# Odd layer of a streaming encoder: GpSimd's weight splits and bias fills cut into pieces of 256 columns, VectorE's low halves moved behind its selection work, ScalarE's copies of transposed weights moved ahead of its counts

## The chip, the cores and the metric

The kernel runs on one core of one Trainium2 chip. The metric is the device time of one execution in microseconds, from launch to end; the span is the part from the first to the last instruction in the profile. Lower is better.

## The reference, cut to what matters

One inference step of a two-layer encoder for 1056 tokens in fp32: 1024 of a prompt (8 tiles of 128 rows) and 32 of a sample (a ninth tile). The even layer runs two other attention mixers; each layer ends in a residual, a layer norm, a SwiGLU feed-forward net of width 2816 and a second layer norm. The change touches the mixer of the odd layer, which has two groups of heads:

- C: 8 heads of sliding-window attention with a sink logit (at most 256 keys for a tile of the prompt).
- D: 8 heads of attention over the 256 keys that an indexer picks for each query. The score of a key is a weighted sum of four relu'd dot products, and `lax.top_k(score, 256)` picks:

```python
dots = jnp.einsum('bqhe,bke->bqhk', q_idx, k_idx) * (D_IDX ** -0.5)
score = jnp.einsum('bqh,bqhk->bqk', w_idx * (H_IDX ** -0.5), jax.nn.relu(dots))
_, sel = lax.top_k(jnp.where(chunk_visible(q_pos, k_pos), score, NEG), n_sel)
```

The mixer's outputs go through one output projection.

## The kernel before

**Products.** A weight matrix is cut into units of 1024 x 128, which lie in SBUF as 128 x 1024. A unit is loaded by SyncE's queue into one of two slots of `w_raw`. GpSimd splits it into a rounded high half `w_hi` and the rest `w_lo` (in the odd layer `split`, lines 1024 and 1026: an add of zero and a subtract, each over 1024 columns). `w_split` counts the halves, 2 a unit; the load of unit n waits until unit n - 2 is split, TensorE's `ready` waits for unit n itself, and `split(u)` waits until TensorE has done the last job of unit u - 2 (`d_done`). A job is one unit times a chunk of up to 384 tokens: 8 blocks of three matmuls (lines 1126 to 1128).

**The odd layer, in stages.** Index scores: TensorE multiplies, ScalarE takes relu, VectorE sums four heads into `acc_s` (line 2568), between them the first jobs. Then 72 steps, one for each pair of a head pair and a tile: 36 of C, 36 of D. Then the output projection (24 jobs, units 11 to 18).

**The selection.** A threshold per query is found by 32 rounds of a bit search over `acc_s`, one in each of the steps 0 to 31. A round: VectorE's `select_update` waits until ScalarE's counts of the round before are in (`counted`), writes `enough` (L2148), the threshold and `trial` (L2153); then VectorE counts in four tiles (L2161) and ScalarE in three (`count_below`, L1675), both against `trial`. The steps 32 to 41 hold the last update and seven masks (`select_mask`, L2192 to L2201, and `select_exact`).

**A step n of C.** The order on each engine is written out by hand and held by semaphores:

- TensorE: scores of step n + 1 (L1471), transposes of the softmax weights of step n - 1 into one of two PSUM banks (L1492), a job in 18 of the 36 steps, side transposes (keys and values L1521, an output of a finished head pair L1536), the product with the values for step n - 2 (L1510).
- VectorE: `maxima(n)` (scores plus bias, L2454), `weights(n - 1)` (a reciprocal), `side(n - 1)` (the low half of an output, `oOTl`, L2495), `job_low` (low halves of D's keys `dKL` and queries `dQH`), the round.
- ScalarE: `exps(n)` (L2013), `count_below(n)`, `prob_rows(n - 1)` (the copy of the transposed weights from PSUM to `cProbT`, L2003, which frees the bank), `output_rows(n - 2)` (L2030, L2031; waits for the product with the values), `job_copy`, `job_high`, `side(n)` (rows of keys and values L1967, high half of an output `oOTh` L1989).

The two transposition banks are used in turn by `od_transpose_order`: a transpose waits until the one two places before it is evicted (`o_evicted`, `bank_free`). For an output the eviction is counted by VectorE's low half. A job waits until the job before it is copied out (`o_kt`, done by ScalarE's `job_copy`).

GpSimd's `fill_bias` spreads a head's far bias over 768 columns (D only, L1048) and sets the masked corners.

Of the kernel before, what the change touches and what calls it, by code (L numbers as in the profile page):

```python
# [18 lines left out]
F32 = mybir.dt.float32  # L19
# [3 lines left out]
ALU = mybir.AluOpType  # L23
ACT = mybir.ActivationFunctionType

P = 128
# [276 lines left out]
def build(nc, io):  # L303
    ctx = ExitStack()
    with ctx:
# [114 lines left out]
        def index_bank(e):  # L420
# [15 lines left out]
                 "e_zero", "e_bok", "e_pool", "e_kc", "e_kst", "e_vst", "e_ost", "e_old", "e_res", "lam_ld",  # L436
                 "o_scores", "o_soft", "o_exps", "o_sink", "o_rcp", "o_pv", "o_onorm", "o_mask",
                 "o_t", "o_tev0", "o_tev1", "o_lo", "o_y", "o_kt", "o_hi", "o_chi", "o_oth", "o_dve",
                 "o_zero", "o_bok", "o_pool", "o_kst", "o_ost", "o_old", "o_res",
                 *(f"o_cache{k}" for k in range(3)),  # L440
                 *(f"{n}{k}" for n in ("e_vc", "e_bld", "o_bld") for k in range(2))]
        S = {n: sem(n) for n in names}
# [453 lines left out]
        def _(pool):  # L896
# [114 lines left out]
            def odd_layer():  # L1011
                ln, d0 = At("LN1"), At("D0")
                steps = [0]

                def split(u):
                    n, slot = BASE["OD"]["units"] + u, o_unit_slot(u)
                    pool.wait_ge(w_loaded[slot], n // 2 * 32)
                    if u < 2:
                        pool.wait_ge(S["d_done"], d0("jobs", 6 if u == 0 else 9))
                    else:  # L1020
                        pool.wait_ge(S["d_done"], o_jobs({0: 6, 1: 5}.get(u - 2, 3 * (u - 1))))
                    pool.wait_ge(S["w_split"], n * 2)
                    raw = w_raw[:, slot, :]
                    pool.tensor_tensor(WH[slot][:, :], raw, zero[:, 0:1].to_broadcast([P, D_MODEL]), ALU.add).then_inc(S["w_split"], 1)  # L1024
                    pool.wait_ge(S["w_split"], n * 2 + 1)
                    pool.tensor_tensor(WL[slot][:, :], raw, WH[slot][:, :].bitcast(F32), ALU.subtract).then_inc(S["w_split"], 1)

                def settled(ins):
                    steps[0] += 1
# [9 lines left out]
                def fill_bias(q):  # L1039
                    kind = OD_KINDS[q]  # L1040
                    width = WINDOW[kind] * P
                    pool.wait_ge(S[f"o_bld{q % 2}"], 16 * P // BIAS_ROWS * MAPS * (q // 2 + 1))
                    for m in range(MAPS):
                        rows = o_bias(q, m)
                        if width > NEAR:
                            pool.wait_ge(S["o_pool"], steps[0])
                            far = rows[:, width - NEAR:width - NEAR + 1].to_broadcast([P, width - NEAR])
                            settled(pool.tensor_tensor(rows[:, 0:width - NEAR], zero[:, 0:1].to_broadcast([P, width - NEAR]), far, ALU.add))  # L1048
                        mask(rows[0:HD, width - HD:width], 0)
                        if kind == "C":  # L1050
                            mask(rows[HD:P, 0:HD], HD)
                            h = MAPS * q + m
                            pool.wait_ge(S["o_pool"], steps[0])
                            settled(pool.tensor_tensor(rows[:, width:width + 1], zero[:, 0:1], sinks[:, h:h + 1], ALU.add))
                    pool.wait_ge(S["o_pool"], steps[0])
                    pool.sem_inc(S["o_bok"], 1)
# [594 lines left out]
        def _(act):  # L1651
# [257 lines left out]
            def odd_layer():  # L1909
# [136 lines left out]
                cache_keys(0)  # L2046
                for n in range(OD_C):
                    exps(n)
                    if n < BITS:
                        count_below(n)  # L2050
                    if n:
                        prob_rows(n - 1, 0)
                    if n >= 2:
                        output_rows(n - 2)
                    if n in OD_JOB_AT:
                        job_copy(OD_JOB_AT[n])
                    if n in OD_HIGH_AT:
                        job_high(OD_HIGH_AT[n])
                    side(n)
# [66 lines left out]
        def _(dve):  # L2126
# [304 lines left out]
            def odd_layer():  # L2431
# [65 lines left out]
                def side(n):  # L2497
                    for what, g, k in od_side(n):
                        if what == "cache" and g == 2:
                            cache_low()  # L2500
                        elif what == "o":
                            output_low(g, k)

                dve.wait_ge(S["stores"], At("D0")("stores", 32))
                dve.wait_ge(S["o_kt"], len(OD_HEAD))
                link(dve.memset(ps[:, 0:4, 2 * P:2 * P + 1], 0.0))
                for n in range(OD_STEPS):
                    maxima(n)
                    if n:
                        weights(n - 1)  # L2510
                    if 1 <= n <= OD_C:
                        side(n - 1)
                    if n - 1 in OD_HIGH_AT:
                        job_low(OD_HIGH_AT[n - 1])
                    if n >= OD_C:
                        side(n)
                    for what, k in SELECT_AT.get(n, []):
                        if what == "round":
                            if k == 0:
                                select_start()  # L2520
                            else:
                                select_update(k)
                            select_count(k)
                        elif what == "last":
                            select_update(BITS)
                        elif what == "exact":
                            select_exact(k)
                        else:
                            select_mask(k)
                weights(OD_STEPS - 1)  # L2530
                for k in (1, 2):
                    output_low(OD_LAST, k)
# [89 lines left out]
```

## Time and profile before

| | |
|---|---|
| median of 3 runs | 3077.51 us (3075.11 to 3077.84) |
| the profiled execution | 3075.54 us, span 3073.7 us |
| TensorE busy | 2901.5 us (94%) |
| VectorE, ScalarE, GpSimd busy | 1241.8, 1004.5, 797.8 us |
| chain that ended last | TensorE 83%, ScalarE 8%, VectorE 7% |
| index scores of the odd layer | about 1562 to 1626 us of the span |
| C steps with the 32 rounds | about 1626 to 1836 us |
| masks and first D steps | about 1836 to 1915 us |
| rest of D, then the output projection | about 1915 to 2118, 2118 to 2200 us |

The table is read as shares of one span. TensorE is the engine of the whole kernel, but in slices 21 to 24 of 40, which hold the C steps and the masks, it is busy 7 to 9 tenths, and its granted clock falls to 7 or 8 tenths, while VectorE and ScalarE are busier there than almost anywhere else.

### The profile page before, as it was taken

The numbers are of one execution on the slowest core, as the hardware profiler recorded it, in microseconds if no ns is written. First come the engines' busy times: TensorE is split into PE (matmuls) and PEld (weight loads), VectorE is DVE, ScalarE is ACT, GpSimd is POOL, SyncE is SP. The second block draws the span as 40 slices with busy tenths as digits, with TensorE's granted clock in tenths as the row PEclk, the third lists the DMA queues.
The fourth block names the chain that finished last, engine by engine and source line by source line (L and its number), as shares of the span: only waits on it lengthen the run. The fifth ranks groups of instructions, "written<-read, shape, count | busy, mean of one in ns | idle before, by whom it ended". The sixth has DMA issues, their size and how long they took to land.

```text
span 3073.7 us, 46551 instructions
## 1 busy us (share of the span) xinstructions
PE 2901.5 (94%) x18006; PEld 2743.9 (89%) x18041; DVE 1241.8 (40%) x2950; ACT 1004.5 (33%) x2357; POOL 797.8 (26%) x436
## 2 busy tenths in 40 slices
PE   7999999998999999999897877999989999999997
PEld 6999999898999999999776766878889999999995
DVE  4666544225332222222628788331253222222234
ACT  3777766304000000000438873552130000000004
POOL 2000000432334333333121111311223333333330
PEclk9999999999999999999997887999999999999998
DMA  5122111311111111111011111121111111111101
GB/s 151 47 76 74 53 53 54 113 42 35 42 41 41 55 48 41 48 41 48 9 37 43 34 39 39 29 100 42 42 35 42 41 52 46 45 48 41 48 27 57
DMA packets 223922, 153.38 MB, mean 50 GB/s; under 512 B 30770, under 2 KB 200434, under 8 KB 223794
## 3 DMA queue, kind: packets, MB, share of 16 engines
q1 hardware_dynamic: 223138, 151.41, 16.3%
q8 instruction: 82, 1.34, 0.2%
q10 hardware_dynamic: 656, 0.26, 0.0%
q14 instruction: 46, 0.38, 0.0%
HBM read 124.34 MB, written 27.28 MB: 49 GB/s over the span
## 4 chain that ended last, share of the span: by engine, by line
PE 83%; ACT 8%; DVE 7%; issue 1%; DMA 0%; POOL 0%; ACTq 0%; DVEq 0%; POOLq 0%
PE ps L1126 23%; PE ps L1128 22%; PE ps L1127 22%; PE ps L1254 3%; PE ps L1510 2%; PE ps L1352 2%; ACT sel_mask L1675 2%; PE ps L1233 1%; PE ps L1221 1%; PE ps L1222 1%; PE ps L1492 1%; DVE yc L2383 1%; ACT dProb L2013 1%; DVE Hl L2414 1%; DVE sd L2379 1%
## 5 line engine op out<-in xcount | busy, mean ns | idle before, releaser
L1126 PE MATMUL ps<-Xh,w_hi 128*128 128x352 f32 (+3 forms) x3408 | 1124.4, 330 | 32.8 <-DVE Xl L2388 24.9
L1128 PE MATMUL ps<-Xh,w_lo 128*128 128x352 f32 (+3 forms) x3408 | 1105.8, 324 | 0.0
L1127 PE MATMUL ps<-Xl,w_hi 128*128 128x352 f32 (+3 forms) x3408 | 1105.6, 324 | 0.0
L1126 PEld LDWEIGHTS ps<-Xh,w_hi 128*128 128x128 f32 (+1 forms) x3408 | 647.9, 190 | 42.8 <-issue 33.8
L1127 PEld LDWEIGHTS ps<-Xl,w_hi 128*128 128x128 f32 (+1 forms) x3408 | 649.0, 190 | 1.1
L1128 PEld LDWEIGHTS ps<-Xh,w_lo 128*128 128x128 f32 (+1 forms) x3408 | 646.6, 190 | 0.5
L926 POOL TENSOR_TENSOR w_hi<-w_raw,zero 128x1024 fp32r<-128x1024 f32 x135 | 255.3, 1891 | 1091.8 <-PE ps L1128 1016.7
L2412 DVE TENSOR_TENSOR hid_f<-ps,gate_s 128x352 f32<-128x352 f32 x132 | 69.2, 524 | 770.7 <-PE ps L1128 770.7
L1126 PE MATMUL ps<-Hh,w_hi 128*128 128x352 f32 x1056 | 343.4, 325 | 9.7 <-DVE Hl L2414 9.7
L1898 ACT ACTIVATE gate_s<-ps 128x352 f32<-128x352 f32 x132 | 61.3, 465 | 889.7 <-PE ps L1128 889.7
L1128 PE MATMUL ps<-Hh,w_lo 128*128 128x352 f32 x1056 | 341.2, 323 | 0.0
L1127 PE MATMUL ps<-Hl,w_hi 128*128 128x352 f32 x1056 | 339.7, 322 | 0.0
L928 POOL TENSOR_TENSOR w_lo<-w_raw,w_hi 128x1024 fp32r<-128x1024 f32 x135 | 328.9, 2436 | 10.6
L2423 DVE TENSOR_TENSOR Y<-ps,Y 128x352 f32<-128x352 f32 x480 | 249.8, 524 | 193.3 <-PE ps L1128 193.3
L1902 ACT ACTIVATE Hh<-hid_f 128x352 fp32r<-128x352 f32 x132 | 65.7, 497 | 455.3 <-DVE hid_f L2412 455.3
L1126 PEld LDWEIGHTS ps<-Hh,w_hi 128*128 128x128 f32 x1056 | 198.2, 188 | 15.8 <-DVE Hl L2414 15.8
L1127 PEld LDWEIGHTS ps<-Hl,w_hi 128*128 128x128 f32 x1056 | 198.5, 188 | 0.0
L1128 PEld LDWEIGHTS ps<-Hh,w_lo 128*128 128x128 f32 x1056 | 198.1, 188 | 0.0
L2414 DVE TENSOR_TENSOR Hl<-hid_f,Hh 128x352 fp32r<-128x352 f32 x132 | 99.8, 756 | 85.1 <-ACT Hh L1902 85.1
L1024 POOL TENSOR_TENSOR w_hi<-w_raw,zero 128x1024 fp32r<-128x1024 f32 x19 | 36.6, 1929 | 375.2 <-PE ps L1128 263.9
L981 POOL TENSOR_TENSOR eBias<-zero,eBias 128x384 f32<-128x384 f32 (+1 forms) x12 | 14.9, 1244 | 397.1 <-DMA eBias<-bias_rows 396.8
L1254 PE MATMUL ps<-eV,eProbT 128*128 128x64 f32 (+1 forms) x888 | 110.0, 273 | 2.5 <-ACT eProbT L1780 2.3
(234 smaller groups left out, 3483.4 us busy)
## 6 DMA issues: line engine op xcount, KB each, us to landing
w_raw<-in_w_ffn_in_dram SPq DMA_DIRECT2D x176, 256.0 KB, 3.1
w_raw<-in_w_ffn_out_dram SPq DMA_DIRECT2D x88, 256.0 KB, 2.8
w_raw<-in_w_in_even_dram SPq DMA_DIRECT2D x48, 256.0 KB, 3.4
Xh<-o_park SPq DMA_DIRECT2D x13, 528.0 KB, 6.0
Xl<-o_park SPq DMA_DIRECT2D x13, 528.0 KB, 6.9
w_raw<-in_w_in_odd_dram SPq DMA_DIRECT2D x26, 256.0 KB, 3.4
x_in<-in_x_prompt_dram SPq DMA_DIRECT2D x8, 512.0 KB, 8.7
w_raw<-in_w_out_even_dram SPq DMA_DIRECT2D x16, 256.0 KB, 3.3
```

The source lines that it names most:

```text
L926: pool.tensor_tensor(view(WH[w][:, :]), raw, zeros, ALU.add).then_inc(S["w_split"], 1)
L928: pool.tensor_tensor(view(WL[w][:, :]), raw, view(WH[w][:, :]).bitcast(F32), ALU.subtract).then_inc(S["w_split"], 1)
L1126: pe.matmul(out, wh, hi, start=first, stop=False)
L1127: pe.matmul(out, wh, lo, start=False, stop=False)
L1128: return pe.matmul(out, wl, hi, start=False, stop=last)
L1254: mm = pe.matmul(e_out(n)[:, cols], eProbT[:, 4 * k + b, :], eV[g % 2][:, v0 + j, cols], start=(j == 0), stop=(j == last))
L1352: mm = pe.matmul(ps[:, bank, 0:CH], mean_w[:, :], src[:, k, cs], start=(k == 0), stop=(k == KB - 1))
L1510: mm = pe.matmul(o_out(n)[:, HD * m:HD * m + HD], o_probT(n)[:, 4 * k + b, :], o_values(g)[:, v0 + j, HD:P], start=(j == 0), stop=(j == last))
L1902: act.activation(Hh[:, b, cs], hid_f[:, b, cs], ACT.Copy).then_inc(S["hidh"], 1)
L2412: dve.tensor_tensor(hid_f[:, b, cs], ps[:, 3 + c, 0:CH], gate_s[:, b, c, :], ALU.mult).then_inc(S["hid"], 1)
L2414: dve.tensor_tensor(Hl[:, b, cs], hid_f[:, b, cs], Hh[:, b, cs].bitcast(F32), ALU.subtract).then_inc(S["hidl"], 1)
L2423: ins = dve.tensor_tensor(Y[:, m, cs], ps[:, j % 6, 0:CH], Y[:, m, cs], ALU.add)
```

## The change

Four edits, all in the odd layer:

1. GpSimd's `split` runs each half in four pieces of 256 columns, each waiting for the piece before (`o_piece`), and counts `w_split` by an instruction of its own.
2. `fill_bias` spreads the 768 far columns in three pieces of 256.
3. ScalarE calls `prob_rows(n - 1)` ahead of `count_below(n)` in the C steps.
4. VectorE's low halves (`side` and `job_low`, now in `lows`) come behind the round, or behind the mask, in the steps up to 35. From step 36 on their place is as it was.

```diff
@@ gpsimd, odd_layer, split(u) @@
-                    pool.wait_ge(S["w_split"], n * 2)
                     raw = w_raw[:, slot, :]
-                    pool.tensor_tensor(WH[slot][:, :], raw, zero[:, 0:1].to_broadcast([P, D_MODEL]), ALU.add).then_inc(S["w_split"], 1)
-                    pool.wait_ge(S["w_split"], n * 2 + 1)
-                    pool.tensor_tensor(WL[slot][:, :], raw, WH[slot][:, :].bitcast(F32), ALU.subtract).then_inc(S["w_split"], 1)
+                    pieces = [slice(a, a + D_MODEL // 4) for a in range(0, D_MODEL, D_MODEL // 4)]
+                    for part in pieces:
+                        pool.wait_ge(S["o_piece"], piece[0])
+                        piece[0] += 1
+                        pool.tensor_tensor(WH[slot][:, part], raw[:, part], zero[:, 0:1].to_broadcast([P, D_MODEL // 4]), ALU.add)\
+                            .then_inc(S["o_piece"], 1)
+                    pool.wait_ge(S["o_piece"], piece[0])
+                    pool.sem_inc(S["w_split"], 1)
...
@@ fill_bias(q) @@
-                            far = rows[:, width - NEAR:width - NEAR + 1].to_broadcast([P, width - NEAR])
-                            settled(pool.tensor_tensor(rows[:, 0:width - NEAR], zero[:, 0:1].to_broadcast([P, width - NEAR]), far, ALU.add))
+                            far = rows[:, width - NEAR:width - NEAR + 1].to_broadcast([P, NEAR])
+                            for a in range(0, width - NEAR, NEAR):
+                                pool.wait_ge(S["o_pool"], steps[0])
+                                settled(pool.tensor_tensor(rows[:, a:a + NEAR], zero[:, 0:1].to_broadcast([P, NEAR]), far, ALU.add))
@@ scalar, odd_layer, steps of C @@
                     exps(n)
+                    if n:
+                        prob_rows(n - 1, 0)
                     if n < BITS:
                         count_below(n)
-                    if n:
-                        prob_rows(n - 1, 0)
@@ vector, odd_layer @@
+                def lows(n):
+                    if 1 <= n <= OD_C:
+                        side(n - 1)
+                    if n - 1 in OD_HIGH_AT:
+                        job_low(OD_HIGH_AT[n - 1])
+                    if n >= OD_C:
+                        side(n)
+
                     maxima(n)
                     if n:
                         weights(n - 1)
-                    if 1 <= n <= OD_C:
-                        side(n - 1)
-                    if n - 1 in OD_HIGH_AT:
-                        job_low(OD_HIGH_AT[n - 1])
                     if n >= OD_C:
-                        side(n)
+                        lows(n)
                     for what, k in SELECT_AT.get(n, []):
...
+                    if n < OD_C:
+                        lows(n)
```

The low half's loop has the same form as the high half's, with the subtract.

## Rows read from the trace of the kernel before

**Rows 1.** Busy time by stretch: us, PE, PEld, DVE, ACT, POOL busy (instructions), PEclk, DMA.
```profile
1625.00:1838.00 213.00, 174.46 (x983) 150.54 (x989) 170.25 (x658) 180.03 (x490) 30.80 (x28) 0.80 0.15 42
```

**Rows 2.** Waits of ACT, 1625 to 1838: for whom, us in total, times, longest.
```profile
ACT oO L2030 <- PE ps L1510: 18.0, 11, 3.5
ACT sel_mask L1675 <- DVE trial L2153: 13.8, 13, 2.0
```

**Rows 3.** Waits of PE, 1625 to 1838, same columns.
```profile
PE ps L1492 <- ACT cProbT L2003: 16.3, 8, 3.4
```

**Rows 4.** POOL by form: line, operation, shape, count, busy us, mean ns, idle before.
```profile
L1026 POOL TENSOR_TENSOR w_lo<-w_raw,w_hi 128x1024 fp32r<-128x1024 f32 x19 | 46.3, 2438 | 1.5
L1024 POOL TENSOR_TENSOR w_hi<-w_raw,zero 128x1024 fp32r<-128x1024 f32 x19 | 36.6, 1929 | 375.2 <-PE ps L1128 263.9 <-issue 111.1 <-POOL w_lo L1026 0.2
L928 POOL TENSOR_TENSOR w_lo<-w_raw,w_hi 128x544 fp32r<-128x544 f32 x1 | 1.4, 1363 | 0.1
L926 POOL TENSOR_TENSOR w_hi<-w_raw,zero 128x544 fp32r<-128x544 f32 x1 | 1.1, 1095 | 51.9 <-PE ps L1128 51.9
```

**Rows 5.** Instructions in order, end of the index scores: start us, us, operation, idle before.
```profile
1574.79 2.33 DVE L2568 SCALAR_TENSOR_TENSOR acc_s<-rel_s,iw_tm,acc_s 128x512 f32<-128x512 f32 x3
...
1614.64 2.42 POOL L1026 TENSOR_TENSOR w_lo<-w_raw,w_hi 128x1024 fp32r<-128x1024 f32 x1
1617.23 2.16 POOL L1024 TENSOR_TENSOR w_hi<-w_raw,zero 128x1024 fp32r<-128x1024 f32 x1 [0.17 <-POOL w_lo L1026]
...
1614.89 7.86 DVE L2568 SCALAR_TENSOR_TENSOR acc_s<-rel_s,iw_tm,acc_s 32x544 f32<-32x544 f32 x3
...
1622.78 0.87 ACT L1967 ACTIVATE oV<-ps 128x384 f32<-128x384 f32 x2 [6.76 <-DVE acc_s L2568]
```

**Rows 6.** Instructions in order, round 9 with the split of unit 4.
```profile
1672.48 1.89 POOL L1024 TENSOR_TENSOR w_hi<-w_raw,zero 128x1024 fp32r<-128x1024 f32 x1 [49.33 <-issue]
1672.93 1.47 DVE L2148 TENSOR_TENSOR enough<-n_found,n_most 128x7 int32<-128x7 f32 x1 [0.23 <-ACT sel_mask L1675]
1674.45 2.37 POOL L1026 TENSOR_TENSOR w_lo<-w_raw,w_hi 128x1024 fp32r<-128x1024 f32 x1
1674.64 2.21 DVE L2153 TENSOR_SCALAR trial<-threshold 128x7 int32<-128x7 int32 x1
...
1676.88 1.04 ACT L1675 ACTIVATE sel_mask<-acc_s,trial 128x896 bf16<-128x896 f32 x1 [2.02 <-DVE trial L2153]
```

**Rows 7.** Instructions in order, a count on VectorE beside the split of unit 5.
```profile
1702.49 1.89 POOL L1024 TENSOR_TENSOR w_hi<-w_raw,zero 128x1024 fp32r<-128x1024 f32 x1 [17.61 <-PE ps L1128]
...
1703.30 1.01 DVE L2161 TENSOR_SCALAR_CACHE_REDUCE sel_mask<-acc_s,trial 128x768 bf16<-128x768 f32 x1
```

**Rows 8.** Instructions in order, waits in steps 15 and 20.
```profile
1715.71 1.09 PE L1492 MATMUL ps<-ident,cProb 128*128 128x128 f32 x4 [1.10 <-ACT cProbT L2003]
...
1751.71 1.04 ACT L1675 ACTIVATE sel_mask<-acc_s,trial 128x896 bf16<-128x896 f32 x1 [1.40 <-DVE trial L2153]
...
1755.33 0.30 PE L1536 MATMUL ps<-ident,oO 128*128 128x128 f32 x1 [2.86 <-ACT cProbT L2003]
...
1756.31 0.31 ACT L2030 ACTIVATE oO<-ps,oRc 128x64 f32<-128x64 f32 x1 [1.13 <-PE ps L1510]
```

**Rows 9.** Instructions in order, TensorE in steps 29 and 30.
```profile
1814.51 0.45 PE L1536 MATMUL ps<-ident,oO 128*128 128x128 f32 x1 [2.11 <-DVE oOTl L2495]
...
1819.77 1.09 PE L1492 MATMUL ps<-ident,cProb 128*128 128x128 f32 x4 [2.61 <-ACT cProbT L2003]
```

**Rows 10.** Instructions in order, VectorE in the first mask (step 32).
```profile
1835.72 1.14 DVE L2148 TENSOR_TENSOR enough<-n_found,n_most 128x7 int32<-128x7 f32 x1
...
1837.77 1.75 DVE L2194 TENSOR_SCALAR sel_mask<-acc_s,threshold 128x384 bf16<-128x384 f32 x1
...
1844.86 0.49 DVE L2194 TENSOR_SCALAR sel_mask<-acc_s,threshold 128x512 bf16<-128x512 f32 x1
```

**Rows 11.** One of six alike: GpSimd's split in the output projection.
```profile
2136.29 1.89 POOL L1024 TENSOR_TENSOR w_hi<-w_raw,zero 128x1024 fp32r<-128x1024 f32 x1 [7.08 <-PE ps L1128]
```

More of the change, by code:

```diff
@@ L438, in build @@
                  "o_t", "o_tev0", "o_tev1", "o_lo", "o_y", "o_kt", "o_hi", "o_chi", "o_oth", "o_dve",
-                 "o_zero", "o_bok", "o_pool", "o_kst", "o_ost", "o_old", "o_res",
+                 "o_zero", "o_bok", "o_pool", "o_piece", "o_kst", "o_ost", "o_old", "o_res",
                  *(f"o_cache{k}" for k in range(3)),
@@ L1013, in odd_layer @@
                 steps = [0]
+                piece = [0]
                 def split(u):
@@ L1021, in split @@
                         pool.wait_ge(S["d_done"], o_jobs({0: 6, 1: 5}.get(u - 2, 3 * (u - 1))))
-                    pool.wait_ge(S["w_split"], n * 2)
                     raw = w_raw[:, slot, :]
-                    pool.tensor_tensor(WH[slot][:, :], raw, zero[:, 0:1].to_broadcast([P, D_MODEL]), ALU.add).then_inc(S["w_split"], 1)
-                    pool.wait_ge(S["w_split"], n * 2 + 1)
-                    pool.tensor_tensor(WL[slot][:, :], raw, WH[slot][:, :].bitcast(F32), ALU.subtract).then_inc(S["w_split"], 1)
+                    pieces = [slice(a, a + D_MODEL // 4) for a in range(0, D_MODEL, D_MODEL // 4)]
[6 more added lines that the diff above has]
+                    pool.sem_inc(S["w_split"], 1)
+                    for part in pieces:
+                        pool.wait_ge(S["o_piece"], piece[0])
+                        piece[0] += 1
+                        pool.tensor_tensor(WL[slot][:, part], raw[:, part], WH[slot][:, part].bitcast(F32), ALU.subtract)\
+                            .then_inc(S["o_piece"], 1)
+                    pool.wait_ge(S["o_piece"], piece[0])
+                    pool.sem_inc(S["w_split"], 1)
                 def settled(ins):
```

## The prediction

> **What bounds the kernel now.** I read the page's busy table first, then the slices, then the busy time by stretch. TensorE carries the kernel at 94%, so an edit in the odd layer counts only where TensorE is held up. The 213 us of the C steps are such a place: TensorE is busy 174.5 us, its granted clock is 0.80, ScalarE is busy 180.0 us and VectorE 170.3 us [rows 1]. No engine is full; the three wait for each other in turn. The waits by engine say for whom. ScalarE idles 31.8 us: 18.0 us in 11 waits for TensorE's product with the values and 13.8 us in 13 waits for VectorE's `trial` [rows 2]. TensorE's largest wait is 16.3 us in 8 places for a transposition bank that ScalarE's `cProbT` copy has not yet freed [rows 3]. So a gain must come out of ScalarE's 31.8 us, and a removed wait pays only where ScalarE does not meet a TensorE wait a little later in the same step.
>
> **Part 1, GpSimd's pieces.** The price. A high half takes 1.929 us at 1024 columns and 1.095 us at 544, a low half 2.438 and 1.363 [rows 4]: 1.74 and 2.24 ns a column. Carried down to 256 columns that is an estimated 0.59 and 0.72 us a piece. Between two GpSimd instructions, the second waiting for the first, lie 0.08 us (1672.48 + 1.89 to 1674.45) [rows 6]. Eight pieces take 4 x 0.59 + 4 x 0.72 + 7 x 0.08 = 5.8 us against 1.93 + 0.08 + 2.44 = 4.45 us: 1.35 us longer for each of 19 splits. Before them GpSimd was idle 375 us in all [rows 4], and in the tightest place, the output projection, 7.08 us before each split [rows 11], so I cost it at nothing; without that cover it would be 19 x 1.35 = 26 us. `w_split` rises later by as much, and SyncE's load queue, which waits for it, has the same 7 us to give. The far columns of a bias fill grow by two more short instructions per map, and the next head pair's bias is wanted a whole head pair later: nothing.
>
> What it buys. Two-input work on VectorE stops while GpSimd runs: `enough` started at 1672.93 and ended when the high half did (1674.40 against 1674.37), `trial` at 1674.64 and ended with the low half (1676.85 against 1676.82). ScalarE then waited 2.02 us with its counts [rows 6]. The counts on VectorE do not stop: 1.01 us at 1703.30, in the middle of a split [rows 7]. This collision stands three times, at equal places of the three pairs of head pairs. In pieces, `enough` waits for what is left of one piece and `trial` for at most one more, some 1 us in place of 3.4, and ScalarE has its exponentials to do meanwhile. I take 1.8 of each 2.02: 5.4 us; bounds 0 and 6.1.
>
> At the end of the index scores the last three sums for 32 rows stand one behind each GpSimd instruction, 7.86 us; three of nearly the same length without GpSimd take 2.33 us. ScalarE waited 6.76 us for the last of them, and the first score of the C steps comes behind it [rows 5]. In pieces each sum waits for at most one piece: 3 x (0.72 + 0.78) = 4.5 us, so 3.4 to 5.5 us are saved (the upper end: no wait at all), or nothing if more pieces slip in between two sums. I take 3.5.
>
> **Part 2, low halves behind the round.** Where an output is finished, VectorE waits for ScalarE's high half before it may write `trial`, and ScalarE then waits for `trial`. Three collisions apart, the 13.8 us hold 13.8 - 3 x 2.0 = 7.8 us of this [rows 2]. One is step 20: 1.40 us for `trial`, and later in the step 1.13 us for TensorE, whose output transpose had waited 2.86 us for a `cProbT` copy standing behind the counts [rows 8]. Parts 2 and 3 together remove both: 2.5 us. For the other 6.4 us I followed ScalarE's line step by step: about half of it comes where ScalarE meets TensorE's wait afterwards, which then only grows. I take 3.2; bounds 0 and 6.4. What VectorE adds behind the round is work that it did before the round, so its own sum is unchanged.
>
> What is late next: the low half of an output frees a transposition bank, now some 2 to 3 us later. In step 29 TensorE already waits 2.11 us for it [rows 9]; there the value product and the next scores move back by about 2 us. In the other steps the transpose two places on is behind a job or behind ScalarE's next exponentials.
>
> **Part 3, transposed weights ahead of the counts.** ScalarE's work is the same in both orders. The copy no longer stands behind the counts, which with it hold 3.6 us (1751.71 to the transpose that it releases at 1755.33) [rows 8], so TensorE's 16.3 us for `cProbT` [rows 3] should go almost whole. But most of it is no gain: in consecutive job steps the job waits anyway for the job before it to be copied out, which stays behind the counts. It pays where a job starts a triple: step 15, 1.10 us [rows 8], since ScalarE waits longer than that for TensorE in the same step; and step 30, where 2.61 us go [rows 9] but about 2 us are given to the later low half: 0.5. I take 1.6 in sum. Bounds: nothing, and the 16.3. The cost, `counted` later for VectorE by one short copy, is covered because VectorE's next update comes after its own counts, maxima and reciprocal.
>
> **The masks.** Two instructions of the first mask step are stopped now, 1.14 and 1.75 us, against 0.49 for the second kind, with more columns, free [rows 10]: about 2.2 us lost. With 5.8 us of pieces in place of 4.45, up to five of VectorE's two-input instructions meet one piece each, 5 x 0.66 = 3.3 us. This costs between -2.2 and +1.1 us; ScalarE's earlier counts give some of it back. I take 0. The Trainium skill ("SBUF — State Buffer", section "SBUF: two separate sides", in my words: the port pair that VectorE and GpSimd share is locked for a whole instruction, and an instruction with two SBUF inputs blocks fully against one of GpSimd that reads SBUF) speaks for the upper end: every such instruction would pay a piece, and the sum would be 1.1 us smaller. The trace agrees as far as `enough` and `trial` go.
>
> **The sum.** 5.4 + 3.5 + 2.5 + 3.2 + 1.6 + 0 = 16.2 us. Behind 1915 us nothing else changes that TensorE would wait for, and the shift is carried through the D steps, the projection and the net. The profiled execution took 3075.5 us (span 3073.7), so 3059.3; the median of the three runs lies 2.0 us above it, so 3061.
>
> **The rivals.**
> - *TensorE takes it all.* ScalarE's line is freed, but its 18.0 us of waits for TensorE grow by what goes elsewhere: job, value product, copy and the next job follow each other whatever ScalarE does. For it: 11 waits of up to 3.5 us [rows 2]. Against: the three collisions stand in steps where ScalarE meets no such wait. Left would be the 3.5 us of the sums and about half of the collisions, 6 us in all: 3071.
> - *Everything goes.* Both kinds of ScalarE's waits vanish, 31.8 us, and 5.5 us at the sums, and TensorE, less idle, holds its clock: 3077.5 - 37 = 3040. Against: TensorE is bound by its own order in six or more of the 18 job steps.
> - *Piece after piece.* GpSimd takes the pair again at once, and VectorE pays nearly the whole split over several instructions. Then the 8.9 us of part 1 go and the rest stays: 3077.5 - 7.3 = 3070. Against: `enough` came in within the 0.08 us between the halves [rows 6].
> - *Banks held (slower).* The low half, behind 3 us of counts, frees its bank when TensorE already stands before it, and TensorE's order passes this on to the job and the value product. Ten outputs leave the C steps; at 3 us each that is 30 us, less 16 of gain: 3091. It decides from the point at which VectorE's low half ends behind the job of its step. For it: the 2.11 us in step 29 [rows 9]. Against: it is the only long wait of its kind there, and the round itself starts earlier by VectorE's wait for the high half.
>
> **How the numbers follow.** The forecast has 0.60, TensorE takes it all 0.17, everything goes 0.08, piece after piece 0.08, banks held 0.07. A measurement of this kernel tells about 0.2%, 6.2 us, from no change, so the line is 3071.3. Faster: 0.57 of the forecast, 0.10 and 0.05 of the two at the line, 0.08 of everything goes: 0.80. Same: 0.03 + 0.07 + 0.03 = 0.13. Slower: 0.07. The range goes from 3046 (the forecast's upper bounds for the sums, 5.5, the collisions, 6.1, the other `trial` waits, 6.4, step 20's 2.5, the masks' 2.2 and half of the 16.3, which is 31) to 3073, which takes in most of the two at the line.
>
> **What would show it.** Right: the C steps with rounds shorter by about 13 us, ScalarE's wait for `trial` under 3 us, `enough` and `trial` nowhere above 0.9 us, TensorE's wait for `cProbT` under 4 us, and the last sums of the index scores in some 4.5 us. Wrong, each for its step: ScalarE's waits for TensorE above 25 us (taken by TensorE); `enough`, `trial` and the sums as long as before (piece after piece); TensorE's waits for `oOTl` above 6 us (banks held); GpSimd's split later than TensorE's `ready` in the projection (part 1's cover). The prediction as a whole is wrong if the time is not below 3073.

## The result and the profile after

The changed kernel takes 3048.82 us (median of 4 runs, 3047.09 to 3058.21) against 3077.68 us of the kernel before beside it (4 runs, 3075.11 to 3077.87): ratio 0.9914, 95% interval 0.9894 to 0.9935. The profiled execution took 3047.09 us (span 3045.3), 28.5 us less than the one before. I had forecast 3061 us, 16 us less. The direction and the places were right; the gain, 28.9 us by the medians, was nearly twice the sum.

To see where it came from I set two marks: the start of GpSimd's first split of the odd layer and the start of its split of unit 13, the first inside the stage of the output projection (units 11 and 12 are split ahead of it, in the D steps). The expectations call this mark the first split of the projection. The row between the marks and the row from round 1 to round 32 (starts of `enough`) are read as: stretch, us, busy time of TensorE (number), of its weight loads, VectorE, ScalarE, GpSimd, granted clock, DMA. First the kernel before:

```profile
1546.37:2124.84 578.47, 494.38 (x3008) 414.17 (x3026) 333.44 (x1121) 356.35 (x930) 98.21 (x76) 0.88 0.15 46
1631.47:1835.72 204.25, 168.12 (x950) 146.27 (x956) 163.05 (x617) 171.37 (x466) 28.60 (x27) 0.80 0.13 39
```

and the changed kernel, with the row that answers to [rows 1] last:

```profile
1548.89:2096.26 547.37, 478.32 (x3008) 402.66 (x3025) 319.99 (x1121) 354.76 (x930) 119.06 (x170) 0.92 0.16 48
1629.46:1813.28 183.82, 158.77 (x946) 138.68 (x952) 155.40 (x619) 169.19 (x464) 35.16 (x60) 0.86 0.16 45
...
1625.50:1813.30 187.80, 159.99 (x951) 139.25 (x955) 159.34 (x631) 173.17 (x474) 38.20 (x66) 0.86 0.16 47
```

Between the marks the kernel is 31.1 us shorter (the layer starts 2.5 us later in this execution). TensorE runs the same 3008 recorded matmuls. Its idle time, length less busy time, falls from 84.1 to 69.1 us: 15.0 us. Its busy time falls from 494.4 to 478.3 us: 16.1 us, at a mean granted clock of 0.92 in place of 0.88. The forecast's 16.2 us is the first half; the second half is a term that its sum did not have.

The waits of the C steps (1623 to 1815 us; engine, line, for whom, us in total, times, longest) answer to [rows 2, 3, 9]:

```profile
DVE enough L2162 <- ACT sel_mask L1689: 20.9, 16, 3.2
...
ACT oO L2044 <- PE ps L1524: 9.4, 9, 2.0
...
PE ps L1550 <- DVE oOTl L2509: 4.9, 1, 4.9
...
ACT oOTh L2003 <- DMA o_park<-oOTl: 3.9, 2, 2.3
```

ScalarE's wait for `trial` (13.8 us) and TensorE's for `cProbT` (16.3) are gone from the list, and ScalarE's wait for TensorE halved from 18.0 us. VectorE's waits have changed their reason more than their length: 20.4 us for ScalarE's high halves are gone, and it waits 20.9 us for ScalarE's counts (3.7 before). ScalarE, busy 169.2 of 183.8 us, is the fullest engine of the rounds. New are two waits of ScalarE for `o_park`, the transfer that parks an output.

The end of the index scores, answering to [rows 5], and round 9, answering to [rows 6] (start us, us, operation, idle before):

```profile
1617.41 3.34 DVE L2588 SCALAR_TENSOR_TENSOR acc_s<-rel_s,iw_tm,acc_s 32x544 f32<-32x544 f32 x3
...
1620.78 0.87 ACT L1981 ACTIVATE oV<-ps 128x384 f32<-128x384 f32 x2 [2.35 <-DVE acc_s L2588]
...
1669.32 2.69 POOL L1028 TENSOR_TENSOR w_hi<-w_raw,zero 128x256 fp32r<-128x256 f32 x4 [40.33 <-issue]
1670.24 0.40 DVE L2162 TENSOR_TENSOR enough<-n_found,n_most 128x7 int32<-128x7 f32 x1 [1.50 <-ACT sel_mask L1689]
1670.88 0.47 DVE L2167 TENSOR_SCALAR trial<-threshold 128x7 int32<-128x7 int32 x1
1672.06 1.05 ACT L1689 ACTIVATE sel_mask<-acc_s,trial 128x896 bf16<-128x896 f32 x1
1672.19 3.19 POOL L1035 TENSOR_TENSOR w_lo<-w_raw,w_hi 128x256 fp32r<-128x256 f32 x4 [0.18 <-POOL w_hi L1028]
```

The three sums take 3.34 us in place of 7.86; `enough` and `trial` 0.40 and 0.47 us in place of 1.47 and 2.21, and the count after them has no idle time before it. A split takes 2.69 + 0.18 + 3.19 = 6.06 us.

### The profile page after: what moved, and what is told of

Same layout as the page of the kernel before. It is cut to its first block, busy times and chain, and to the rows that moved or that the text cites. A ratio compares the mean times of both kernels' runs of the same rounds, so it can differ in the third digit from the quotient of the medians.

```text
span 3045.3 us, 46723 instructions
## 1 busy us (share of the span) xinstructions
PE 2887.9 (95%) x18006; PEld 2735.1 (90%) x18041; DVE 1227.5 (40%) x2950; ACT 1003.4 (33%) x2357; POOL 825.7 (27%) x566
## 4 chain that ended last, share of the span: by engine, by line
PE 83%; ACT 7%; DVE 6%; issue 2%; POOL 1%; DMA 1%; SPq 0%; ACTq 0%; DVEq 0%; POOLq 0%
PE ps L1140 23%; PE ps L1142 22%; PE ps L1141 22%; PE ps L1268 3%; PE ps L1524 2%; PE ps L1366 2%; PE ps L1247 1%; PE ps L1235 1%; PE ps L1236 1%; PE ps L1506 1%; ACT dProb L2027 1%; DVE yc L2397 1%; DVE Hl L2428 1%; DVE sd L2393 1%; ACT dProbT L2017 1%
## 5 line engine op out<-in xcount | busy, mean ns | idle before, releaser
L926 POOL TENSOR_TENSOR w_hi<-w_raw,zero 128x1024 fp32r<-128x1024 f32 x135 | 255.5, 1892 | 1090.2 <-PE ps L1142 1015.2
L2426 DVE TENSOR_TENSOR hid_f<-ps,gate_s 128x352 f32<-128x352 f32 x132 | 69.1, 524 | 770.7 <-PE ps L1142 770.7
L928 POOL TENSOR_TENSOR w_lo<-w_raw,w_hi 128x1024 fp32r<-128x1024 f32 x135 | 329.0, 2437 | 10.6
L1028 POOL TENSOR_TENSOR w_hi<-w_raw,zero 128x256 fp32r<-128x256 f32 x76 | 48.8, 642 | 324.7 <-PE ps L1142 219.4
```

The costliest lines, as they stand in the source:

```text
L926: pool.tensor_tensor(view(WH[w][:, :]), raw, zeros, ALU.add).then_inc(S["w_split"], 1)
L928: pool.tensor_tensor(view(WL[w][:, :]), raw, view(WH[w][:, :]).bitcast(F32), ALU.subtract).then_inc(S["w_split"], 1)
L2426: dve.tensor_tensor(hid_f[:, b, cs], ps[:, 3 + c, 0:CH], gate_s[:, b, c, :], ALU.mult).then_inc(S["hid"], 1)
```

## The experiments

The first six runs take the change apart: P (pieces on GpSimd), L (low halves behind the round), R (transposed weights first). For each its two rows follow, as above. In the table idle and busy are TensorE's between the marks, in the profiled execution; idle in C is that of the second row; the ratio is to the kernel before beside it.

| kernel | median us | ratio (95%) | idle | busy | idle in C |
|---|---|---|---|---|---|
| before | 3076 to 3078 | | 84.1 | 494.4 | 36.1 |
| P | 3068.71 | 0.9980 (0.9971 to 0.9989) | 76.7 | 494.4 | 35.0 |
| L | 3065.43 | 0.9965 (0.9952 to 0.9977) | 80.9 | 487.4 | 32.2 |
| R | 3075.09 | 0.9999 (0.9990 to 1.0008) | 79.1 | 494.8 | 31.0 |
| L + R | 3064.61 | 0.9968 (0.9955 to 0.9980) | 78.2 | 490.0 | 29.1 |
| P + L | 3060.50 | 0.9950 (0.9937 to 0.9963) | 73.5 | 489.6 | 29.2 |
| P + R | 3066.80 | 0.9967 (0.9956 to 0.9978) | 68.6 | 494.5 | 26.7 |
| all | 3048.82 | 0.9914 (0.9894 to 0.9935) | 69.1 | 478.3 | 25.1 |
| all, again | 3050.23 | 0.9918 (0.9904 to 0.9932) | 70.5 | 480.6 | 26.9 |

Each idle and busy figure comes from one execution. The two profiles of the same changed kernel differ by 1.4 us in idle, 2.3 in busy and 1.9 in idle in C, so differences of that size between rows are not told apart. The first mark itself moves between 1545.6 and 1551.4 us from profile to profile, ahead of every edit.

**P, the pieces alone.**

```diff
@@ gpsimd: split and fill_bias as in the change; scalar and vector as before @@
+                    for part in pieces:
...
+                            for a in range(0, width - NEAR, NEAR):
```

> Only GpSimd's splits and fills in pieces; low halves ahead of the round and counts ahead of the weights as before. Theory A (each edit removes a wait of its own, they add, and TensorE's higher granted clock comes on top where its idle time goes): 3 to 5 us at the index end (last three sums in some 3.3 us, as after), about 5 us at rounds 9, 18 and 27, and 2 to 5 us from TensorE's jobs at a higher clock: 10 to 15 us faster than before, 3062 to 3067; ScalarE's wait for trial down from 13.8 to some 8 us. Theory B (the edits pay only together, since TensorE takes what one alone frees): the sums only, 3 to 5 us faster; C steps shortened by no more than 2 us. Theory C (one edit carries the whole): 25 us faster or more.

```profile
1545.64:2116.69 571.05, 494.39 (x3008) 412.97 (x3025) 321.30 (x1121) 356.21 (x930) 119.25 (x171) 0.88 0.15 46
1626.26:1827.57 201.31, 166.31 (x950) 144.35 (x956) 156.80 (x618) 171.04 (x466) 36.16 (x62) 0.81 0.14 41
```

Measured 3068.71 us, 6 to 8 us faster: below theory A, above B. The index end gave its 4.4 us (from the split of unit 2 to round 1: 18.80 to 14.37 us). The collisions went (rounds 9 to 10, 18 to 19, 27 to 28: 8.10, 8.10, 8.11 to 5.08 us each, 9.1 us together), but the steps right behind them grew: 10 to 11 from 6.98 to 10.97, 19 to 20 from 8.12 to 9.08, 28 to 29 from 8.25 to 9.57. ScalarE's wait for `trial` fell to 9.3 us (some 8 expected), TensorE's idle time in the C steps by 1.1 us only. The largest of the three growths is seen in the trace, on GpSimd, SyncE's queue, ScalarE and VectorE:

```profile
1656.54 0.69 DVE L2509 TENSOR_TENSOR oOTl<-ps,oOTh 128x512 fp32r<-128x512 f32 x1 [1.78 <-ACT oOTh L2003]
...
1669.05 3.19 POOL L1035 TENSOR_TENSOR w_lo<-w_raw,w_hi 128x256 fp32r<-128x256 f32 x4 [0.18 <-POOL w_hi L1028]
...
1672.32 0.92 SPq L633 DMA_DIRECT2D w_raw<-in_w_in_odd_dram  x2
1673.28 3.75 SPq L788 DMA_DIRECT2D oBias<-bias_rows  x8
...
1677.54 0.43 SPq L811 DMA_DIRECT2D o_park<-oOTl  x1
...
1681.44 0.60 ACT L2003 ACTIVATE oOTh<-ps 128x512 fp32r<-128x512 f32 x1 [3.14 <-DMA o_park<-oOTl]
...
1682.07 0.69 DVE L2509 TENSOR_TENSOR oOTl<-ps,oOTh 128x512 fp32r<-128x512 f32 x1 [5.13 <-ACT oOTh L2003]
```

The first output had been ready since 1657.23 us, the end of its low half. Its parking stands in SyncE's queue behind the load of a unit that waits for this split, and behind eight bias rows, and the second output shares its buffer. Pieces make the split 6.06 us long in place of 4.34 (1672.48 to 1676.82 before [rows 6]), while the round behind it became shorter. Before, the parking had landed at 1684.47 us, 2.3 us ahead of the second output's high half (1686.78); now ScalarE waits 3.14 us for it, and VectorE 5.13 us behind ScalarE. This wait (1.6 to 3.1 us) stands in all five profiles of the table that have the pieces, and in none of the four without them. The changed kernel's second one, 2.3 us in step 30, comes with the low halves: it stands in every profile of the table that has L, and in no other.

**L, the low halves alone.**

```diff
@@ vector: lows(n) behind the round for n < OD_C; gpsimd and scalar as before @@
-                    if 1 <= n <= OD_C:
-                        side(n - 1)
...
+                    if n < OD_C:
+                        lows(n)
```

> Only the low halves of outputs and jobs behind the round on VectorE; whole splits on GpSimd, counts ahead of the weights. Theory A: VectorE's 20.4 us of waits for ScalarE's high halves go, ScalarE's waits for trial outside the three collisions go (7.8 us of 13.8), about half of it pays: 4 to 7 us faster, and none at the index end or at rounds 9, 18, 27. Theory B: within 2 us of before, ScalarE's wait for TensorE's value products growing from 18.0 us by what the waits for trial lose. Theory C: 25 us faster or more.

```profile
1551.43:2119.77 568.34, 487.40 (x3008) 410.10 (x3026) 334.98 (x1121) 355.62 (x930) 99.24 (x76) 0.89 0.15 47
1636.57:1832.32 195.75, 163.57 (x942) 143.20 (x948) 163.58 (x617) 169.34 (x463) 27.88 (x26) 0.84 0.14 41
```

Measured 3065.43 us, 10.8 us faster, more than theory A gave. Idle time fell by 3.1 us, as A had it (ScalarE's wait for `trial` from 13.8 to 6.1 us, what the three collisions hold), busy time by 7.0 us, which A had not.

**R, the transposed weights alone.**

```diff
@@ scalar: as in the change; gpsimd and vector as before @@
+                    if n:
+                        prob_rows(n - 1, 0)
                     if n < BITS:
                         count_below(n)
-                    if n:
-                        prob_rows(n - 1, 0)
```

> Only the transposed weights ahead of ScalarE's counts; whole splits, low halves ahead of the round. Theory A: TensorE's waits for cProbT fall from 16.3 to under 4 us, but jobs wait for the copy of the job before anyway: 1 to 4 us faster. Theory B: nothing, within 2 us of before, since VectorE's counted comes later by one copy and its trial with it. Theory C: 25 us faster or more.

```profile
1549.86:2123.78 573.92, 494.84 (x3008) 416.35 (x3025) 334.14 (x1121) 356.39 (x930) 97.91 (x76) 0.89 0.15 46
1635.26:1827.52 192.26, 161.31 (x954) 141.53 (x960) 164.24 (x618) 171.40 (x466) 28.62 (x27) 0.86 0.14 42
```

Measured 3075.09 us, the time before, as theory B has it, but not for B's reason. The C steps are 12.0 us shorter, and ScalarE's wait for TensorE falls from 18.0 to 9.7 us. The D steps gave 7.3 us of it back, between the splits of unit 10 and unit 11 (71.28 us before); another 3.5 us lie ahead of the first mark of this execution, where the edit changes nothing. That stretch, and two parts of it:

```profile
1881.41:1960.02 78.61, 70.77 (x410) 60.65 (x411) 35.67 (x108) 35.56 (x92) 8.91 (x6) 0.80 0.09 25
...
1900.00:1915.00 15.00, 13.24 (x94) 11.11 (x93) 6.93 (x20) 8.71 (x18) 0.00 (x0) 0.96 0.24 71
1915.00:1935.00 20.00, 20.00 (x90) 16.75 (x91) 3.24 (x18) 7.63 (x21) 3.50 (x4) 0.50 0.06 13
```

TensorE paused 1.8 us in the first 15 us. Then the clock was granted at the lower of its two levels, 1.2 GHz, for 20 us in which TensorE never stopped. Over the stretch it was busy 70.8 us, against 62.9 before and 60.1 with the whole change.

**L and R.**

```diff
@@ vector as in L, scalar as in R, gpsimd as before @@
```

> Low halves behind the round and transposed weights first; whole splits. Theory A: the sum of the two alone and little more, 8 to 14 us faster than before, with the index end as before (three sums in 7.86 us) and the stops at rounds 9, 18 and 27 still there. Theory B: clearly more than the two alone added (over 5 us more). Granted clock in the C steps between 0.80 and 0.86 in both; if the clock is what the idle time of TensorE sets, it is the nearer to 0.86 the shorter the C steps are.

```profile
1545.60:2113.80 568.20, 490.02 (x3008) 411.42 (x3026) 336.56 (x1121) 355.77 (x930) 98.19 (x76) 0.89 0.16 47
1630.68:1823.67 192.99, 163.88 (x946) 143.02 (x952) 165.40 (x617) 170.06 (x464) 27.86 (x26) 0.83 0.14 41
```

Measured 3064.61 us: the time of L, as theory A has it, and not the surplus of B. Idle time in C falls by 7.0 us, less than 3.9 + 5.2 alone; between the marks it falls by 5.9, less than 3.1 + 5.0. The granted clock of its C steps is 0.83, below L's 0.84 though they are shorter, so it does not follow their length.

**P and L, P and R.**

```diff
@@ P + L: gpsimd and vector as in the change, scalar as before @@
@@ P + R: gpsimd and scalar as in the change, vector as before @@
```

> Pieces and low halves behind the round, counts ahead of the weights as before. Idle time of TensorE between the two marks, before 84.2 us: if the parts add, 7.6 + 3.3 = 10.9 us less; if the low halves behind the round are what lets the collisions pay (VectorE no longer stands for ScalarE's high half), 13 to 15 us less. Time 3055 to 3062, by how the granted clock falls.

```profile
1549.04:2112.18 563.14, 489.63 (x3008) 411.67 (x3025) 320.65 (x1121) 354.85 (x930) 120.44 (x170) 0.89 0.16 47
1630.68:1824.86 194.18, 165.03 (x942) 143.94 (x948) 156.32 (x618) 168.76 (x463) 34.93 (x60) 0.81 0.15 43
```

> Pieces and transposed weights first, low halves ahead of the round. If the parts add: 7.6 + 5.1 = 12.7 us less idle time of TensorE. If the low halves are needed for the collisions to pay: 8 to 11 us less, with VectorE's wait for ScalarE's high half of some 5 us still there in step 10 to 11. Time 3056 to 3066, by how the granted clock falls.

```profile
1549.15:2112.21 563.06, 494.45 (x3008) 413.00 (x3025) 320.46 (x1121) 355.88 (x930) 119.69 (x170) 0.88 0.16 47
1630.81:1819.27 188.46, 161.75 (x940) 141.40 (x946) 156.09 (x618) 170.49 (x466) 35.46 (x60) 0.85 0.15 44
```

P + L has 10.6 us less idle time: the parts add (7.4 + 3.1), and the low halves are not what lets the collisions pay. P + R has 15.5 us less, as much as the whole change, more than the parts' sum of 12.4; I had expected at most 12.7. That points, by one profile, to the weights as what lets the collisions pay. P + L lies where its time was expected, P + R 0.8 us above; and P + R, with the idle time of the whole change, is 16 to 18 us slower than it: its TensorE is busy 494.5 us where the whole change's is busy 478.3. So the low halves, added to P + R, take nothing from the idle time and 14 to 16 us from the busy time.

**All, again.** No edit; beside the three runs after it.

> The whole change once more, beside the next three on one chip. Between the first split of the odd layer and the first of its output projection TensorE was busy 494.3 us and idle 84.2 us before, and 478.3 and 69.0 us with the change. The parts alone took from the idle time 7.6 us (pieces), 3.3 (lows), 5.1 (weights) and 6.0 (lows and weights), from the busy time -0.1, 6.9, -0.5 and 4.3. Theory A2 (idle time adds by parts, 7.6 + 6.0 = 13.6 of 15.1; the rest of the gain is busy time that a higher granted clock shortens): idle about 69 us again, busy 478 to 484 us, so 23 to 31 us faster than before. Theory B2 (the parts help each other in the waits): the same time, but not from the busy column.

Measured 3050.23 us (6 runs, 3045.54 to 3058.34); idle 70.5, busy 480.6 us. Theory A2's first half holds as a sum: the idle time that P, L and R take alone (7.4 + 3.1 + 5.0 = 15.5) is met by the whole (15.0 and 13.6). The parts are not independent, since L + R falls 2 us short of its sum and P + R exceeds its own by 3. By time, from the ratios, they don't add up: 6.2 + 10.8 + 0.3 = 17.3 us of 25 to 26.5. The rest is busy time: L alone took 7.0 us from it, and 13.8 and 16.1 us went only with all three.

**All, low halves early where there is no round.**

```diff
-                    if n >= OD_C:
+                    late = n < OD_C and any(what == "round" for what, _ in SELECT_AT.get(n, []))
+                    if not late:
                         lows(n)
...
-                    if n < OD_C:
+                    if late:
                         lows(n)
```

> The change, but in the steps without a round (32 to 35, the last update and the masks) the low halves stand ahead again, as before the change. With the change TensorE waits 8.5 us there for a low half behind a mask. If that wait is on the path: the stage of the masks shorter by 2 to 5 us (53.2 with the change), the kernel by as much. If VectorE's masks set the stage: no change within 1 us, and the wait only moves to ScalarE's or VectorE's.

In the changed kernel TensorE waits 8.5 us for a low half behind a mask, and the stage of the masks (split of unit 9 to unit 10, from round 32) is:

```profile
1831.60 1.08 PE L1506 MATMUL ps<-ident,cProb 128*128 128x128 f32 x4 [8.50 <-DVE oOTl L2509]
...
1813.28:1866.44 53.16, 39.14 (x237) 35.81 (x237) 45.73 (x127) 22.91 (x75) 10.69 (x17) 0.78 0.12 36
```

With the edit that wait is gone, and the same stage:

```profile
1815.96:1868.89 52.93, 39.96 (x235) 35.83 (x237) 45.47 (x127) 22.76 (x75) 10.83 (x17) 0.77 0.12 36
```

0.2 us less; the kernel 3048.56 us against 3050.23, ratios to before 0.9910 (0.9897 to 0.9923) and 0.9918 (0.9904 to 0.9932), which are not told apart. So the 8.5 us were free. That VectorE's masks set this stage fits its 45.7 us of busy time, the most of any engine there, but was not tested by itself.

**P, and all, with own columns for the third output.**

```diff
-            oOTh, oOTl = sb("oOTh", [P, 4 * P], F32R, s), sb("oOTl", [P, 4 * P], F32R, s)
+            oOTh, oOTl = sb("oOTh", [P, 4 * P + DEC], F32R, s), sb("oOTl", [P, 4 * P + DEC], F32R, s)
...
-                    elif 3 * g + k >= 1:
+                    elif 3 * g + k >= 1 and k < 2:
                         act.wait_ge(S["o_ost"], 32 * (3 * g + k))
```

> The pieces alone, and the third output of each head pair (its last, short columns) high and low in columns of their own, so that ScalarE's high half does not wait until the output before it has been parked by its transfer. With the pieces alone step 9 to 10 became 3.0 us shorter (8.10 to 5.08) and step 10 to 11 4.0 us longer (6.98 to 10.97), where ScalarE waited 3.1 us for the parking and VectorE 5.1 us for ScalarE's high half. Theory D (the collisions' gain was handed to the parking wait): step 10 to 11 back to 7 to 8.5 us, the C steps with rounds 3 to 5 us shorter than the 201.3 of the pieces alone, the kernel as much, 3062 to 3066. Theory B (TensorE's own order takes the gain): ScalarE's wait for the parking gone, but its waits for TensorE longer, and the C steps at 200 to 202 us.

> The change, low halves early in the steps without a round, and the third output's own columns as in the run before. With the change ScalarE still waits 3.9 to 5.4 us for the parking, in 2 places. If it is on the path: 1 to 4 us faster than the change (3049 to 3050 in its runs), 3046 to 3049. If VectorE's rounds and TensorE's order set these steps: no difference beyond 1 us.

P missed both theories, and the whole change its own two. P so: 3070.39 us (ratio 0.9984, 0.9975 to 0.9994), step 10 to 11 at 10.86 us, the parking wait still 3.0 us; the C steps took 201.2 us, in theory B's range, but without its sign. The wait of that step is the second output's for the first, and I had freed the third's. So that the parking takes the gain of the first collision is read from the traces, not shown by removal; parking ahead of the loads was not tried. All so: 3052.01 us (3047.19 to 3070.51; ratio 0.9940, 0.9919 to 0.9962); of 3.9 us of parking waits 1.7 are left, with idle time 67.8 us, and nothing is gained that could be told from the change alone. The wait that went is the third output's, in step 30: from round 30 to 31 it is 4.87 us in place of 6.64, but from 31 to 32 it is 9.25 in place of 7.43, so the next step took what was freed.

**All, and before, with TensorE kept busy.**

```diff
+                def keep_busy(n, count):
+                    pe.wait_ge(S["o_kt"], max([5] + [p for at, p in OD_JOB_AT.items() if at <= n]) + 1)
+                    for _ in range(count):
+                        pe.matmul(ps[:, 7, 0:P], ident_bf[:, :], ident_bf[:, :], start=True, stop=True)
...
+                    if n in (0, 1, 2, 3, 4, 5, 14, 23, 34, 35):
+                        keep_busy(n, 24 if n > 32 else 16)
```

> The change, and small matmuls whose product nobody reads, on TensorE at the end of steps 0 to 5, 14, 23 and 34 to 37 (16 or 24 in a step), where it would idle. Theory A2 (TensorE's idle time brings the granted clock down, and the clock is paid for in the next jobs): granted clock of rounds 1 to 8 up from 0.66 to 0.75 or more, the job of step 6 at 4.45 in place of 4.85 us, those of steps 15 and 24 at 4.45 in place of 5.43 and 5.35; 1 to 5 us faster than the change alone. Rival (the clock does not follow from what TensorE does in these steps): clock and jobs as before, and 0 to 10 us slower, since the small matmuls stand in TensorE's order before the next scores.

> The kernel before with the same small matmuls and none of the three edits, so that the clock is changed and no wait taken away. Theory A2: the jobs of steps 6, 15 and 24 at 4.45 us (6.00, 5.56 and 6.04 before), TensorE at its higher level in the D steps behind the masks (there 62.96 us busy before, 60.1 with the change): 4 to 10 us faster than before. Rival: nothing, or up to 10 us slower.

Rounds 1 to 8 of the kernel before and of the changed kernel, then of the changed one with the small matmuls:

```profile
1631.50:1668.00 36.50, 31.65 (x148) 25.73 (x149) 32.18 (x136) 33.18 (x90) 0.00 (x0) 0.64 0.05 14
...
1629.50:1664.00 34.50, 29.80 (x140) 24.24 (x141) 32.16 (x136) 32.98 (x89) 0.00 (x0) 0.66 0.09 24
```

```profile
1626.90:1661.60 34.70, 29.86 (x204) 25.79 (x204) 32.34 (x136) 33.24 (x89) 0.00 (x0) 0.80 0.09 24
...
2060.00:2107.00 47.00, 43.83 (x260) 38.14 (x262) 7.93 (x26) 17.25 (x38) 0.00 (x0) 0.82 0.00 1
```

and the kernel before, filled, in rounds 1 to 8 and from the split of unit 10 to that of unit 11:

```profile
1634.10:1668.30 34.20, 29.69 (x212) 25.34 (x213) 32.17 (x137) 33.14 (x90) 0.00 (x0) 0.85 0.09 24
...
1889.60:1968.10 78.50, 70.73 (x406) 60.62 (x410) 35.62 (x108) 35.58 (x92) 8.90 (x6) 0.80 0.08 25
```

The clock of the filled stretch rose, 0.66 to 0.80 and 0.64 to 0.85, and the jobs behind the filled pauses became faster, as theory A2 has it: in the kernel before, those of steps 6, 15 and 24 took 4.45, 4.46 and 4.47 us (6.00, 5.56 and 6.04 unfilled), and round 1 to round 32 took 198.7 us in place of 204.3. In the changed kernel they took 4.45, 4.59 and 5.17 us (4.85, 5.43 and 5.35). So in this stretch the clock follows from what TensorE does. The kernels did not get faster: 3055.78 us (3050.23 unfilled) and 3083.0 (ratio 1.0022, 1.0007 to 1.0036). The clock fell later, in D: to a mean of 0.82 from 2060 to 2107 us in the one, and in the other 1889.6 to 1968.1 took 78.5 us (71.3 unfilled). The small matmuls also have a price of their own, 2.2 and 2.5 us in the stage of the masks. Theory A2's second half, that less idle time of TensorE buys the higher clock, fell as a rule for the whole kernel.

**The clock over all runs.** The mean granted clock of every run in the comparisons is known. The 59 runs of the kernel before in three of these comparisons lie at 0.967 to 0.970 and 3071 to 3081 us; 41 of them at 0.968, mean 3076.2. The change and its two variants without small matmuls (21 runs) lie at 0.973 to 0.977 in 17 runs, 3045.5 to 3052.8 us, and at 0.966, 0.968, 0.970 and 0.972 in four, 3070.5, 3065.3, 3058.3 and 3058.2 us. At 0.968 that is 10.9 us below the kernel before, at 0.970 15.9 us below its two runs there (mean 3074.3). These are single runs, but they put the waits at 11 to 16 us of the 25 to 29 and the clock at the rest, as the profile's two columns do.

## Why the prediction was right, and where it was not

- **What bounds the kernel** held for the half of the gain that is idle time: it came out of ScalarE's waits in the C steps and at the index end. The steps from round 1 to round 32 are 20.4 us shorter, where about 13 were forecast; 11.1 of these are idle time of TensorE and 9.3 busy time. ScalarE's waits for `trial` and for TensorE fell from 31.8 to 9.4 us, against 3.9 us of parking that came in.
- **The sums, 3.5 us:** 4.4 in the stage, 3.8 of it idle time. **The collisions, 5.4:** the three steps are 2.8 us shorter each, 8.4 in all. Alone they paid 1.1 us of idle time, with the weights first 4.2 (30.95 to 26.71). The forecast took 0.2 us off each 2.02 for what comes next; alone, the next steps took two thirds of what the three gave (6.3 of 9.1).
- **"I cost it at nothing", the pieces' own price:** right for TensorE, though a split takes 6.06 us and not the 5.8 carried down from two lengths; in the projection GpSimd has 5.4 us left before a split where it had 7.08 [rows 11]. Wrong for SyncE's queue, of which I said that it had the same 7 us to give: I looked at the load behind `w_split` and not at the parking behind the load (1.6 us of the 3.9 in the changed kernel; the other 2.3 come with the low halves).
- **Low halves, 2.5 + 3.2:** step 20 to 21 went from 9.08 to 6.48 us, the 2.5. I had written that parts 2 and 3 together remove it; L alone does (6.48), R alone takes 1.7 us (7.34). L alone took 3.9 us of idle time from the C steps; on top of P + R it takes 1.6 us at most (26.7 to 25.1 and 26.9).
- **Weights first, 1.6:** mis-sized. R alone takes 5.2 us of idle time from the C steps, on top of P + L 2.3 to 4.1. The step that failed is "most of it is no gain: in consecutive job steps the job waits anyway for the job before it to be copied out". ScalarE's wait for TensorE's value products says otherwise: 19.1 us in P + L, 9.4 with R added. I read it so: the earlier transpose brings the job, the value product behind it and so ScalarE's next copies forward.
- **The masks, 0:** the stage is 1.1 us shorter (54.3 to 53.2), with 1.5 us less busy time of TensorE and 0.4 more idle time. The Trainium skill's rule on the port pair ("SBUF — State Buffer", section "SBUF: two separate sides") agrees with the trace so far: `enough` beside a piece takes 0.40 us, against 0.13 to 0.16 free, so it waits for the piece that is running and no longer. What I called two-input work was read too widely: `trial` and the mask's L2194 have one tensor input each and stopped as `enough` did (2.21 and 1.75 us), while the counts, which also have one, did not. So agreement with a rule on two inputs is shown for `enough` and for the sums at the index end.
- **Banks held:** TensorE's waits for `oOTl` reached 13.4 us (4.9 and 8.5), past the 6 us that I had named as its sign. It costs nothing in the masks, and with the 4.9 us step 29 to 30 grew by 2.0 (4.85 to 6.90) while step 30 to 31 shrank by 3.9 (10.58 to 6.64).
- **"Behind 1915 us nothing else changes"** is the sentence that failed, and with it the sum. Idle time there is almost unchanged (0.5 us), but TensorE is busy 2.9 us less from the split of unit 10 to unit 11 and 1.6 us less from unit 12 to unit 13; with 9.3 us less in the C steps and 1.5 in the masks that is nearly all of the 16.1. The two stretches before, then with the change, and the second one in P + R:

```profile
1889.98:1961.26 71.28, 62.94 (x410) 52.94 (x411) 35.90 (x108) 35.55 (x92) 9.10 (x6) 0.90 0.10 27
2021.30:2124.84 103.54, 94.46 (x667) 79.44 (x671) 29.80 (x118) 54.05 (x136) 11.49 (x5) 0.98 0.25 90
...
1866.44:1934.29 67.85, 60.05 (x410) 51.11 (x411) 35.30 (x108) 35.37 (x92) 11.38 (x16) 0.95 0.10 29
1994.30:2096.26 101.96, 92.86 (x667) 77.92 (x671) 29.80 (x118) 54.12 (x136) 12.59 (x11) 1.00 0.25 91
...
2002.30:2112.21 109.91, 101.31 (x667) 83.05 (x671) 29.82 (x118) 54.36 (x136) 12.60 (x11) 0.91 0.24 85
```

  I had a granted clock of 0.80 in front of me [rows 1] and named a held clock only inside the rival "everything goes". Summed over waits alone, 16.2 us, the forecast meets the 13.6 and 15.0 us of idle time. That the time fell into the range at all, 3 us above its lower end, is luck: that end was added up from the upper bounds of waits, and the waits gave only half of the gain. By its size the result lies nearer to "everything goes" (3040) than to the forecast, though 9.4 of the 31.8 us that this rival removes are still there.

What stays open: why the higher level holds through D with all three edits (0.95 to 1.00 in each of the four profiles without small matmuls) and not with P + R (0.91 from unit 12 to 13), whose idle time is the same. L alone, with 80.9 us of idle time, has 0.93 from unit 10 to 11 and 1.00 behind it. The runs show only that the sum of idle time does not decide it, and that filling the pauses moves the fall elsewhere.

## What to carry to other kernels

Take TensorE's busy time and idle time of a stretch apart before and after: here the idle time that three edits took alone summed to within 2 us of the whole, though pairs missed their sums by 2 to 3 us, while the busy column moves with the granted clock and can double a gain or eat it, as it did with R alone. When one engine's semaphore comes later, read the whole queue of transfers that waits for it, not its first entry. Judge one part of a change on top of the others too, since what a part frees is often taken by the next wait in line.

## What was not expected of the hardware

- The granted clock fell to its lower level and stayed there for 20 us of uninterrupted TensorE work (1915 to 1935 us in R), behind 15 us with 1.8 us of pauses.
- Small matmuls in the pauses raised the clock of the first eight rounds, some 34 us, from 0.64 to 0.85, and the kernel was 0.2% slower.
- On GpSimd a quarter of the columns takes about a third of the time: 642 and 759 ns for 256 columns, 1929 and 2438 ns for 1024 [rows 4]; in pieces a split takes 6.06 us in place of 4.34.
